# First block's up-projections from rounded parts, their weights split on GpSimd beside the Fourier sums, and the grouped queries turned inside the attention

## The chip, the cores and the metric

One core of a Trainium2 chip runs the whole program. The metric is device time in microseconds (us), the median of the runs. Engines are called PE (TensorE), DVE (VectorE), ACT (ScalarE), POOL (GpSimd) and SP (SyncE, which here only issues DMAs).

## The reference, cut to what matters

The model is two blocks in a row. The change touches only the first, `first_block`, a two-layer transformer over 512 tokens with a context of 256 tokens that is updated beside it in layer 0 and only read in layer 1. This is what is computed around the change:

```
p_x = h_x @ w_in            # columns: c_kv 256 | k_r 32 | k_g 128 | v_g 128 | f_in 512 | c_q 256 | q_g 512 | gates 3072
y_f = real(fft2(f_in in 4 groups of 128 features, over tokens and features)) @ w_fo
k_nope = rms_norm(c_kv) @ w_uk      # 256 -> 8 heads x 64
v_m    = rms_norm(c_kv) @ w_uv      # 256 -> 8 heads x 64
q_m    = rms_norm(c_q)  @ w_uq      # 256 -> 8 heads x (64 + 32)
k_r, k_g, q rope part, q_g: rotated by position (x1*cos - x2*sin, x1*sin + x2*cos)
y_m = attend(q_m, [k_nope, k_r], v_m) @ w_mo      # latent heads
y_g = attend(rms_norm(q_g), rms_norm(k_g), v_g) @ w_go   # 8 grouped heads on 2 key heads
```

Here c_kv and c_q are called latents, and the products with w_uq, w_uk and w_uv are the up-projections. Layer 0 has 768 tokens with queries (six tiles of 128), layer 1 only 512 (four tiles); keys and values are always six tiles.

## The kernel before, in words

Nearly every large product is made from rounded parts: an operand x is split into hi (x rounded to fp32r, a type that PE multiplies in one pass) and lo (x - hi, rounded too), and a product is three fp32r matmuls, hi*hi + hi*lo + lo*hi (`parts`). The up-projections are an exception: they multiply plain f32, which is one matmul in the code and two PE records in the trace.

Per layer, the order around the change is: `project` (w_in, PE, ending in a barrier of all engines), `fourier`, `latents`, `up`, `attend`, `gated`.

- `fourier` (L943): for each of N groups (N = 8 in layer 0, 4 in layer 1) PE makes two sums against the cosine and sine tables (L970), ACT copies them out (L1002, L1003), PE transforms the features (L980) and ACT copies that (L1009). Beside it DVE runs `prepare_vector` (L1073): sums of squares (L1035 squares, L1036 reduces, L1037 scales), then a wait for one ACT square root (L1017, issued after the fourth group's sums), the inverse root, the scaling of c_kv and c_q (L1088, L1089) and the turn of k_r (L1042 to L1047). POOL does nothing. A barrier ends it.
- `latents`: 24 transposes (20 in layer 1) on PE (L1122), ACT copies them with a gain to the f32 tile CTT (L1137). A second barrier ends it.
- `up`: PE makes two groups of 384 columns per query tile and one of 512 per key tile (L1191), each of two f32 matmuls; ACT copies them (L1202, L1201). DVE writes constant rows and columns (L1264, L1217, L1218), scales k_g and q_g (L1099 to L1103), turns k_g and q_g (x 128x128 and x 128x512 instructions of `turn`, L1042 to L1047), then turns the latent queries and signals `q_turned`. POOL copies k_r into the keys (L1232).
- `attend`: a prologue of transposed pieces, running maxima and the six value tiles of w_uv (L1436, two f32 matmuls each), with three small matmuls ahead of each item (L735), then a loop over steps g (7 per head in layer 0, 6 in layer 1, 16 heads). In a step PE makes a maximum's scores (L1382), the scores (L1412), transposes (L1369) and the values (L1429). The queues are written out by hand: PE's next maximum waits until DVE has taken the one before (`m_taken`, L1546); ACT takes the exponential (L1482); the rounding of p is ACT's (L1486), or DVE's in steps where `on_dve(g)` holds (L1558); POOL makes p_lo (L1603) in order of g; DVE makes the lo parts of pieces (L1536), which PE's next piece waits for.

PE's first instruction of the attention waits for all of ACT's copies, for `q_turned` and for POOL's `ones_ready`.

Of the kernel before, what the change touches and what calls it, by code (L numbers as in the profile page):

```python
# [19 lines left out]
P = 128  # L20
# [88 lines left out]
def build(nc, A, out):  # L109
    ctx = ExitStack()  # L110
    with ctx:
# [57 lines left out]
        CTT = view(at_ft + 4 * T, 4, T)  # L169
# [80 lines left out]
        q_turned = signal("q_turned")  # L250
        r_ready = signal("r_ready")
# [691 lines left out]
        def fourier(nt):  # L943
# [4 lines left out]
            N = len(groups)  # L948

# [7 lines left out]
            with block() as b:  # L957
                @b.sync
                def _(sp):
                    sp.wait_ge(hi_stored.sem, hi_stored.n)  # L960

# [31 lines left out]

                @b.scalar
                def _(act):
# [15 lines left out]

                    for i in range(N + 1):
# [10 lines left out]
            evac_done.n += 3 * N  # L1023

# [48 lines left out]
        def prepare_vector(b, nt, nq):  # L1073
# [6 lines left out]
            def _(dve):  # L1080
# [10 lines left out]
                turn(dve, kr, kr[:, :, 0:16], kr[:, :, 16:32], rope[:, :, 0:16], rope[:, :, 16:32], tmp4(XT, 16))  # L1091

        def grouped_heads(dve, nt, nq):
# [10 lines left out]
            for heads, src in ((KVH, kg), (H, qg)):  # L1104
                for t in range(0, XT, 2):
                    two = src[:, t:t + 2]
                    turn(dve, src, two[:, :, :, 0:32], two[:, :, :, 32:64],
                         bc(rope[:, t:t + 2, 32:64], 2, heads), bc(rope[:, t:t + 2, 64:96], 2, heads),
                         tmp4(2, heads, 32, places=places))


        def transposes(jobs, stores=()):


            with block() as b:
                @b.tensor
                def _(pe):
                    for n, (srcs, evs) in enumerate(jobs):
                        pe.wait_ge(evac_done.sem, evac_done.n + n - 3)
                        for i, src in enumerate(srcs):  # L1120
                            w = src.shape[1]
                            last = pe.transpose(ps[0:w, 2 * (n % 4) + i // 4, (i % 4) * P:(i % 4 + 1) * P], src,  # L1122
                                                ident[:, :])
                        last.then_inc(mm_done.sem, 1)

                @b.scalar
                def _(act):
                    for n, (srcs, evs) in enumerate(jobs):
                        act.wait_ge(mm_done.sem, mm_done.n + n + 1)

                        if before := sum(a < n and a % 2 == n % 2 for a, _, _ in stores):
                            act.wait_ge(tile_stored[n % 2].sem, tile_stored[n % 2].n + 16 * before)
                        for dst, (r0, r1), (c0, c1), gain in evs:
                            src = ps[r0:r1, 2 * (n % 4):2 * (n % 4) + 2, :].rearrange("p a b -> p (a b)")[:, c0:c1]
                            last = (act.activation(dst, src, ACT.Copy) if gain is None
                                    else act.activation(dst, src, ACT.Copy, scale=gain) if isinstance(gain, float)
                                    else act.activation(dst, src, ACT.Identity, scale=gain))  # L1137
                        last.then_inc(evac_done.sem, 1)

                @b.sync  # L1140
                def _(sp):
                    for after, dram, sbuf in stores:
                        sp.wait_ge(evac_done.sem, evac_done.n + after + 1)
                        sp.dma_start(dram, sbuf).then_inc(tile_stored[after % 2].sem, 16)
                    if stores:
                        for i in range(2):
                            sp.wait_ge(tile_stored[i].sem, tile_stored[i].n + 16 * sum(a % 2 == i for a, _, _ in stores))
            mm_done.n += len(jobs)
            evac_done.n += len(jobs)
            for a, _, _ in stores:  # L1150
                tile_stored[a % 2].n += 16


        def latents(nt, nq):

            jobs = []
            for j in range(4):
                n, col = (nt, j * P) if j < 2 else (nq, CQ_COL + (j - 2) * P)
                jobs.append(([P1[:, t, col:col + P] for t in range(n)],
                             [(CTT[:, j, 0:n * P], (0, P), (0, n * P), gcol[:, j:j + 1])]))  # L1160
            transposes(jobs)

# [6 lines left out]
        def up(nt, nq):  # L1169


            n, parts, issue = streams[at_stream[0]]
            at_stream[0] += 1
            uq, uk = slot(0, 2, 768), slot(0, 2, 512, 1536)
            groups = []
            for t in range(nq):
                for h in range(2):
                    groups.append(([(CTT[:, 2 + k, t * P:(t + 1) * P], uq[:, k, h * 384:(h + 1) * 384]) for k in range(2)],
# [2761 lines left out]
```

## Time and profile before

| | us |
|---|---|
| median of 3 runs | 3225.23 (3224.36 to 3227.88) |
| the profiled execution, its own time | 3226.79 |
| its span in the trace | 3225.5 |
| layer 0: up-projections on PE, first start to end | 223.8 to 249.8 |
| layer 1: up-projections on PE, first start to end | 1597.3 to 1618.2 |

Times inside the profile are counted from the start of the span. PE is a pipeline: the pace of matmuls is the distance of their starts, not the length of one record. A row in square brackets at its end tells how long the engine was idle before it and which instruction ended that.

### The profile page before, as it was taken

How to read it: one execution, taken by the hardware profiler on the slowest of the kernel's cores; microseconds unless marked ns; L12 is line 12 of the kernel's file. 1: busy time of each engine (PE TensorE's matmuls, PEld its weight loads, DVE VectorE, ACT ScalarE, POOL GpSimd, SP SyncE). 2: the span in 40 equal slices, each digit the busy share in tenths (PEclk: the TensorE clock that was granted, in tenths of full speed). 3: DMA queues.
4: the chain of work that ended last, by engine and by line, in shares of the span. 5: the costliest groups of instructions: out<-in, count | busy, mean ns of one | idle time of the engine just before them, and what ended most of it. 6: DMA issues, size and time to landing. Idle time of an engine off the chain costs nothing.

```text
span 3225.5 us, 39070 instructions
## 1 busy us (share of the span) xinstructions
PE 3051.8 (95%) x15672; PEld 2481.0 (77%) x15672; DVE 2048.1 (63%) x3044; ACT 1069.3 (33%) x1870; POOL 901.1 (28%) x676
## 2 busy tenths in 40 slices
PE   8999989999999999999999999999998988899889
PEld 4977767888578888879767677588887977787777
DVE  4756876555665555575568755565767586767675
ACT  3135773000142111123247600232224126832274
POOL 2003776454210000002048867400002031342021
PEclk9999999999999999999999999999999999999999
DMA  7501013443321211105110266432221321012200
GB/s 235 178 23 30 8 33 98 111 112 108 131 79 53 79 53 66 65 27 171 40 30 24 60 178 167 150 122 105 105 81 57 98 82 53 14 59 98 76 34 27
DMA packets 206932, 267.80 MB, mean 83 GB/s; under 512 B 29360, under 2 KB 133760, under 8 KB 206112
## 3 DMA queue, kind: packets, MB, share of 16 engines
q1 hardware_dynamic: 204672, 265.30, 25.5%
q8 instruction: 124, 2.03, 0.3%
q14 instruction: 56, 0.46, 0.1%
q10 hardware_dynamic: 2080, 0.01, 0.0%
HBM read 254.65 MB, written 10.52 MB: 82 GB/s over the span
## 4 chain that ended last, share of the span: by engine, by line
PE 36%; DVE 7%; ACT 3%; issue 2%; POOL 1%; DMA 1%; SPq 0%; DVEq 0%; ACTq 0%; POOLq 0%
PE ps L382 15%; PE ps L2137 5%; PE ps L2147 5%; PE ps L2659 2%; PE ps L1429 2%; PE ps L1412 2%; PE ps L1382 1%; PE ps L735 1%; PE ps L1191 1%; PE ps L3335 1%; DVE stat L677 1%; DVE w_lo L414 0%; DMA U<-w_o_dram 0%; PE ps L1369 0%; PE ps L3202 0%
## 5 line engine op out<-in xcount | busy, mean ns | idle before, releaser
L809 POOL TENSOR_TENSOR ht_lo<-HT,ht_hi 128x1024 fp32r<-128x1024 f32 x26 | 65.2, 2512 | 962.3 <-DVE X L730 580.8
L2137 PE MATMUL ps<-ht_hi,w_hi 128*128 128x512 f32 (+1 forms) x832 | 285.0, 343 | 6.0 <-DVE ht_lo L792 4.1
L2137 PE MATMUL ps<-ht_lo,w_hi 128*128 128x512 f32 (+1 forms) x832 | 283.8, 341 | 0.0
L2137 PE MATMUL ps<-ht_hi,w_lo 128*128 128x512 f32 (+1 forms) x832 | 283.8, 341 | 0.0
L2147 PE MATMUL ps<-w_hi,a_hi 128*128 128x512 f32 x640 | 250.9, 392 | 4.3 <-DVE a_lo L2275 4.3
L2147 PE MATMUL ps<-w_hi,a_lo 128*128 128x512 f32 x640 | 249.8, 390 | 0.0
L2147 PE MATMUL ps<-w_lo,a_hi 128*128 128x512 f32 x640 | 249.8, 390 | 0.0
L382 PE MATMUL ps<-w_lo,ht_hi 128*128 128x320 f32 (+2 forms) x800 | 244.7, 306 | 0.0
L615 DVE SCALAR_TENSOR_TENSOR U<-U,stat 128x512 f32<-128x512 f32 x224 | 221.6, 989 | 12.9 <-DMA U<-w_ada_dram 3.1
L1603 POOL TENSOR_TENSOR p_lo<-ring,p_hi 128x512 fp32r<-128x512 f32 x156 | 200.3, 1296 | 87.3 <-DVE p_hi L1558 65.0
L382 PE MATMUL ps<-gate_ht_hi,gate_w_hi 128*128 128x512 f32 (+1 forms) x576 | 211.1, 366 | 5.6 <-issue 5.3
L2197 ACT ACTIVATE U<-ps 128x512 f32<-128x512 f32 (+1 forms) x104 | 51.3, 498 | 471.2 <-PE ps L2137 455.8
L382 PE MATMUL ps<-ht_lo,gate_w_hi 128*128 128x512 f32 (+1 forms) x576 | 204.4, 355 | 0.0
L382 PE MATMUL ps<-gate_ht_hi,w_lo 128*128 128x512 f32 (+1 forms) x576 | 204.3, 355 | 0.0
L1766 ACT ACTIVATE U<-ps,bgate 128x512 f32<-128x512 f32 (+1 forms) x72 | 44.5, 618 | 465.5 <-PE ps L382 365.3
L2137 PEld LDWEIGHTS ps<-ht_hi,w_hi 128*128 128x128 f32 x832 | 158.7, 191 | 25.3 <-DVE ht_lo L792 4.5
L2137 PEld LDWEIGHTS ps<-ht_lo,w_hi 128*128 128x128 f32 x832 | 158.7, 191 | 18.0 <-issue 0.2
L2137 PEld LDWEIGHTS ps<-ht_hi,w_lo 128*128 128x128 f32 x832 | 158.7, 191 | 17.4
L2288 DVE TENSOR_TENSOR ring<-ps,U 128x512 f32<-128x512 f32 x140 | 96.3, 688 | 117.1 <-PE ps L2147 117.1
L382 PE MATMUL ps<-project_w_hi,ht_hi 128*128 128x320 f32 (+1 forms) x512 | 158.4, 309 | 7.1 <-DVE w_lo L414 3.6
L2273 DVE TENSOR_TENSOR U<-U 128x512 f32<-128x512 f32 (+1 forms) x104 | 60.9, 586 | 163.7 <-ACT U L2197 162.8
L2279 DVE TENSOR_TENSOR w_lo<-ring,w_hi 128x4096 fp32r<-128x4096 f32 (+1 forms) x32 | 133.0, 4156 | 38.8 <-ACT w_hi L2204 38.8
(456 smaller groups left out, 8181.6 us busy)
## 6 DMA issues: line engine op xcount, KB each, us to landing
ring<-w_dram SPq DMA_DIRECT2D x30, 2048.0 KB, 7.8
U<-w_ada_dram SPq DMA_DIRECT2D x80, 512.0 KB, 3.7
ring<-w_in_dram SPq DMA_DIRECT2D x48, 512.0 KB, 6.5
ring<-w_in_dram SPq DMA_DIRECT2D x8, 1280.0 KB, 6.1
ring<-a_w_in_dram SPq DMA_DIRECT2D x8, 1280.0 KB, 6.5
U<-w_ada_dram SPq DMA_DIRECT2D x4, 2048.0 KB, 15.2
hi_scratch<-ht_hi SPq DMA_DIRECT2D x2, 3072.0 KB, 9.0
gate_ht_hi<-hi_scratch SPq DMA_DIRECT2D x8, 768.0 KB, 4.4
```

What stands on the lines that cost most here:

```text
L382: last = pe.matmul(ps[0:lhsT.shape[1], bank, 0:cols], lhsT, rhs, start=(k == 0), stop=(k == len(pairs) - 1))
L615: ins = dve.scalar_tensor_tensor(acc, w, by, acc, ALU.mult, ALU.add)
L809: pool.tensor_tensor(HT_LO[:, :, tokens], HT[:, :, tokens], HT_HI[:, :, tokens].bitcast(F32), ALU.subtract).then_inc(ht_ready.sem, 1)
L1412: last = pe.matmul(o, lhsT, rhs, start=(n == 0), stop=(n == len(pairs) - 1))
L1429: last = pe.matmul(o, lhsT[:, t, :], rhs[:, c], start=(n == 0 and t in (0, XT) and t == (XT if j == 6 else 0)), stop=(n == 2 and t == NT - 1))
L1603: pool.tensor_tensor(PL[g % PB][:, :], PF[g % PB], PH[g % PB][:, :].bitcast(F32), ALU.subtract).then_inc(p_split.sem, 1)
L2137: last = pe.matmul(ps[:, g % 4, 0:c1 - c0], lhsT, rhs, start=(k + j == 0), stop=(k == KD - 1 and j == 2))
L2147: last = pe.matmul(ps[:, 4 + z % 4, :], lhsT, rhs, start=(start and j == 0), stop=(stop and j == len(pairs) - 1))
L2273: dve_chain.link(dve, dve.tensor_tensor(r, r, r, ALU.mult))
L2279: dve.tensor_tensor(W_LO[s][:, w], ring[s][:, w], W_HI[s][:, w].bitcast(F32), ALU.subtract).then_inc(split[s].sem, 1)
L2288: dve_chain.link(dve, dve.tensor_tensor(PROD[h], ps[:, 4 + z % 4, :], G_ROWS[:, 0 if t < XT else 1, h * 512:(h + 1) * 512], ALU.mult))
L2659: last = pe.matmul(ps[:, self.banks[i * XT + t], :], lhsT, rhs, start=(k == self.order[0] and n == 0), stop=(k == self.order[-1] and n == 2))
```

## The change

- `fourier` ends without a barrier, and so does `latents`; the square root moves ahead of the fourth group's sums where N is 4 (layer 1).
- While the Fourier sums run, POOL splits the three weights in seven pieces of 128x512, a rounding multiply and a subtract each.
- DVE scales c_q before c_kv and signals each, so that PE may transpose the two c_q latents first.
- ACT copies the transposed latents to a rounded tile (CTT_HI) and DVE makes CTT_LO from the PSUM and CTT_HI. The constant rows and columns are written ahead of this, once PE's last Fourier sums are done.
- The up-projections, those of the values in the prologue too, are three fp32r matmuls per f32 one.
- The turn of the grouped queries leaves `up`: half of it is done by DVE at the end of step 1 and half at the end of step 4 of the attention; PE waits for both before the first grouped head's piece.

```diff
-            with block() as b:
-                @b.sync
-                def _(sp):
-                    sp.wait_ge(hi_stored.sem, hi_stored.n)
+            with block(False) as b:
...
+                @b.gpsimd
+                def _(pool):
+                    one = cst[:, 1:2].to_broadcast([P, 512])
+                    pool.wait_ge(mm_done.sem, mm_done.n)
+                    pool.wait_ge(hi_stored.sem, hi_stored.n)
+                    _, parts, _ = streams[at_stream[0]]
+                    done = 0
+                    for slot_index, at, hi in ((0, 0, UQ_HI), (0, 1536, UK_HI), (1, 0, UV_HI)):
+                        pool.wait_ge(ring_full[slot_index].sem, ring_full[slot_index].n + 16 * parts)
+                        flat = hi[:, :, :].rearrange("p k n -> p (k n)")
+                        for q in range(0, flat.shape[1], 512):
+                            w = ring[slot_index][:, at + q:at + q + 512]
+                            pool.tensor_tensor(flat[:, q:q + 512], w, one, ALU.mult).then_inc(up_rounded.sem, 1)
+                            done += 1
+                            pool.wait_ge(up_rounded.sem, up_rounded.n + done)
+                            pool.tensor_tensor(LO[slot_index][:, at + q:at + q + 512], w, flat[:, q:q + 512].bitcast(F32),
+                                               ALU.subtract).then_inc(up_split.sem, 1)
...
                     for i in range(N + 1):
+                        if i == 3 and root_first:
+                            roots()
                         if i < N:
                             sums(i)
-                        if i == 3:
-                            act.wait_ge(dve_done.sem, dve_done.n + 1)
-                            act.activation(ROOT[:, 0:72], RS[:, 0:72], ACT.Sqrt).then_inc(act_done.sem, 1)
+                        if i == 3 and not root_first:
+                            roots()
                         if i:
                             transform(i - 1)
...
-                dve.tensor_tensor(ckv, ckv, bc(RS[:, 0:nt], 2, 256), ALU.mult)
-                dve_chain.link(dve, dve.tensor_tensor(cq, cq, bc(RS[:, 6:6 + nq], 2, 256), ALU.mult))
+                dve.tensor_tensor(cq, cq, bc(RS[:, 6:6 + nq], 2, 256), ALU.mult).then_inc(latents_scaled.sem, 1)
+                dve.tensor_tensor(ckv, ckv, bc(RS[:, 0:nt], 2, 256), ALU.mult).then_inc(latents_scaled.sem, 1)
...
+        def turn_queries(dve, nt, nq, t):
+
+            spare = [view(at_ot + 4096 + i * S, S) for i in range(4)]
+            turn_heads(dve, grouped(nt, nq)[1], H, t, spare, heads_turned)
...
                 @b.vector
                 def _(dve):
+                    dve.wait_ge(mm_done.sem, sums_done)
                     for i in range(HB - 1):
                         ones_row(dve, i)
...
+                    for n, (_, j, cols) in enumerate(jobs):
+                        dve.wait_ge(evac_done.sem, evac_done.n + n + 1)
+                        src = ps[:, LATENT_BANKS[n]:LATENT_BANKS[n] + 2, :].rearrange("p a b -> p (a b)")[:, 0:cols]
+                        dve.scalar_tensor_tensor(CTT_LO[:, j, 0:cols], src, gcol[:, j:j + 1],
+                                                 CTT_HI[:, j, 0:cols].bitcast(F32), ALU.mult,
+                                                 ALU.subtract).then_inc(latents_split.sem, 1)
...
+                        if g in (0, 2, 4):
+                            pe.wait_ge(latents_split.sem, latents_split.n + 2 + g // 2)
+                        if g in (0, 2 * nq):
+                            pe.wait_ge(up_split.sem, up_split.n + (5 if g else 3))
...
+            turned_at = {1: 0, 4: 2}
...
+                        if h == H and i == 0:
+                            pe.wait_ge(heads_turned.sem, heads_turned.n + len(turned_at))
...
+                        if g in turned_at:
+                            turn_queries(dve, NT, nq, turned_at[g])
...
```

## Rows read from the trace of the kernel before

**Rows 1.** The page's first part: busy time of each engine, its share, instructions.

```profile
PE 3051.8 (95%) x15672; PEld 2481.0 (77%) x15672; DVE 2048.1 (63%) x3044; ACT 1069.3 (33%) x1870; POOL 901.1 (28%) x676
```

**Rows 2.** Chain that ended last, layer 1: start us, us, what.

```profile
1597.30 20.87 PE ps L1191 x56
...
1628.98 1.72 PE ps L1436 x4
```

**Rows 3.** Timeline of PE: start, us, engine line, instruction [idle before, releaser].

```profile
219.17 2.81 PE L1122 MATMUL ps<-ident,U 128*128 128x128 f32 x24 [0.73 <-PEq L135]
223.78 2.50 PE L1191 MATMUL ps<-ring,U 128*128 128x384 f32 x7 [1.80 <-PEq L135]
...
250.72 0.91 PE L735 MATMUL ps<-ident 128*128 128x128 f32 x6 [0.92 <-ACT U L1201]
...
1592.04 4.04 PE L1122 MATMUL ps<-ident,U 128*128 128x128 f32 x20 [3.46 <-PEq L135]
...
1622.09 0.91 PE L735 MATMUL ps<-ident 128*128 128x128 f32 x6 [3.94 <-issue]
```

**Rows 4.** Timeline of PE: pace of fp32r matmuls, 512 columns, then 384.

```profile
500.30 0.39 PE L382 MATMUL ps<-ht_lo,gate_w_hi 128*128 128x512 f32 x1
...
501.69 0.39 PE L382 MATMUL ps<-ht_lo,gate_w_hi 128*128 128x512 f32 x1
...
2880.01 0.33 PE L382 MATMUL ps<-w_lo,b_last 128*128 128x384 f32 x1
...
2880.88 0.33 PE L382 MATMUL ps<-b_w_hi,b_first 128*128 128x384 f32 x1
```

**Rows 5.** Timeline of DVE beside the Fourier sums, layer 0, then layer 1.

```profile
190.47 1.76 DVE L1035 TENSOR_TENSOR U<-U 128x1536 f32<-128x1536 f32 x1
192.26 1.75 DVE L1036 TENSOR_REDUCE stat<-U 128x6 f32<-128x1536 f32 x1
...
208.79 0.60 DVE L687 RECIPROCAL stat<-stat 128x72 f32<-128x72 f32 x1 [1.38 <-ACT stat L1017]
...
1586.02 0.60 DVE L687 RECIPROCAL stat<-stat 128x72 f32<-128x72 f32 x1 [4.58 <-ACT stat L1017]
...
1597.15 1.35 DVE L1264 TENSOR_SCALAR k_hi<-cst 1x768 fp32r<-1x768 f32 x2 [5.50 <-PEq L135]
...
1600.08 1.09 DVE L1099 TENSOR_TENSOR U<-U,stat 128x768 f32<-128x768 f32 x1
```

**Rows 6.** Timeline of DVE: first instruction of the grouped queries' turn, then of the next.

```profile
238.42 0.69 DVE L1042 TENSOR_TENSOR X<-U,rope 128x512 f32<-128x512 f32 x1
...
246.14 0.42 DVE L1042 TENSOR_TENSOR U<-U,rope 128x256 f32<-128x256 f32 x1
```

**Rows 7.** Timeline of POOL in the gates' stage: a weight's split, first alone.

```profile
554.70 1.04 POOL L1780 TENSOR_TENSOR gate_w_hi<-ring,cst 128x512 fp32r<-128x512 f32 x1
555.82 1.29 POOL L1784 TENSOR_TENSOR w_lo<-ring,gate_w_hi 128x512 fp32r<-128x512 f32 x1
...
566.77 1.62 POOL L1784 TENSOR_TENSOR w_lo<-ring,gate_w_hi 128x512 fp32r<-128x512 f32 x1
```

**Rows 8.** Timeline of DVE in the same stretch, and beside POOL at 2484.

```profile
562.68 9.41 DVE L615 SCALAR_TENSOR_TENSOR U<-U,stat 128x512 f32<-128x512 f32 x6
...
573.33 6.32 DVE L615 SCALAR_TENSOR_TENSOR U<-U,stat 128x512 f32<-128x512 f32 x8
...
2484.19 1.29 DVE L677 BATCH_NORM_STATS2 stat<-X 128x6 f32<-128x512 f32 x2
```

**Rows 9.** Timeline of DVE in the attention of layer 0, steps 1 to 5.

```profile
289.11 0.27 DVE L1551 CAST max_rows<-ps 6x128 fp32r<-6x128 f32 x1
...
290.99 0.96 DVE L1546 TENSOR_REDUCE U<-ps 128x1 f32<-128x768 f32 x1 [1.27 <-PE ps L1382]
```

**Rows 10.** Busy time by stretch: us, PE, PEld, DVE, ACT, POOL, granted clock.

```profile
1592.00:1596.00 4.00, 3.96 (x20) 3.83 (x20) 0.00 (x0) 2.18 (x3) 0.00 (x0) 0.57 0.00 0
```

**Rows 11.** Timeline of PE in the attention of layer 0, step 4.

```profile
292.22 0.53 PE L1382 MATMUL ps<-k_hi,q_hi 96*128 96x512 f32 x2
```

More of the change, by code:

```diff
@@ L1103, in grouped_heads, with turn_heads, latents @@
                 dve_chain.link(dve, dve.tensor_tensor(src, src, gains, ALU.mult))
[L1104 to L1115, printed above, removed]
+            for t in range(0, XT, 2):
+                turn_heads(dve, kg, KVH, t, places)
+        def turn_heads(dve, src, heads, t, places, done=None):
+            two = src[:, t:t + 2]
+            turn(dve, src, two[:, :, :, 0:32], two[:, :, :, 32:64],
+                 bc(rope[:, t:t + 2, 32:64], 2, heads), bc(rope[:, t:t + 2, 64:96], 2, heads),
+                 tmp4(2, heads, 32, places=places), done)
+        def turn_queries(dve, nt, nq, t):
+            spare = [view(at_ot + 4096 + i * S, S) for i in range(4)]
+            turn_heads(dve, grouped(nt, nq)[1], H, t, spare, heads_turned)
+        def latents(nt, nq, sums_done):
+            jobs = []
+            for j in (2, 3, 0, 1):
+                n, col = (nt, j * P) if j < 2 else (nq, CQ_COL + (j - 2) * P)
+                jobs.append(([P1[:, t, col:col + P] for t in range(n)], j, n * P))
+            with block(False) as b:
                 @b.tensor
                 def _(pe):
-                    for n, (srcs, evs) in enumerate(jobs):
+                    for n, (srcs, _, _) in enumerate(jobs):
+                        pe.wait_ge(latents_scaled.sem, latents_scaled.n + 1 + n // 2)
                         pe.wait_ge(evac_done.sem, evac_done.n + n - 3)
                         for i, src in enumerate(srcs):
-                            w = src.shape[1]
-                            last = pe.transpose(ps[0:w, 2 * (n % 4) + i // 4, (i % 4) * P:(i % 4 + 1) * P], src,
-                                                ident[:, :])
+                            last = pe.transpose(ps[:, LATENT_BANKS[n] + i // 4, (i % 4) * P:(i % 4 + 1) * P], src, ident[:, :])
                         last.then_inc(mm_done.sem, 1)
@@ L1127, in _ @@
                 def _(act):
-                    for n, (srcs, evs) in enumerate(jobs):
+                    act.wait_ge(hi_stored.sem, hi_stored.n)
+                    for n, (_, j, cols) in enumerate(jobs):
                         act.wait_ge(mm_done.sem, mm_done.n + n + 1)
[L1131 to L1138, printed above, removed]
@@ L1148, in transposes @@
+            latents_scaled.n += 2
             mm_done.n += len(jobs)
             evac_done.n += len(jobs)
[L1150 to L1161, printed above, removed]
+        LATENT_BANKS = (6, 0, 2, 4)
@@ L1236, in up @@
             for s in range(2):
[L1237 removed]
+                ring_full[s].n += 16 * pieces
+            up_split.n += 7
+            latents_split.n += 4
             mm_done.n += len(groups)
@@ L1434, in up_values @@
                         past(pe, evac_done, v_evac, t - 2)
-                        for k in range(2):
-                            last = pe.matmul(ps[:, 5 + t % 3, :], CTT[:, k, t * P:(t + 1) * P], uv[:, k, :], start=(k == 0),
-                                             stop=(k == 1))
+                        tokens = slice(t * P, (t + 1) * P)
+                        pairs = [pair for k in range(2) for pair in parts(CTT_HI[:, k, tokens], CTT_LO[:, k, tokens],
+                                                                          UV_HI[:, k, :], UV_LO[:, k, :])]
+                        for k, (lhsT, rhs) in enumerate(pairs):
+                            last = pe.matmul(ps[:, 5 + t % 3, :], lhsT, rhs, start=(k == 0), stop=(k == len(pairs) - 1))
                         last.then_inc(mm_done.sem, 1)
                     pe.wait_ge(evac_done.sem, v_evac)
+                    pe.wait_ge(up_split.sem, up_split.n)
                     pe.wait_ge(q_turned.sem, q_turned.n)
```

80 lines of the change are left out of this document (51 added, 29 removed).

## The prediction

> **What bounds the kernel now.** I read the page's first part first: PE is busy 95% of the span, DVE 63%, POOL 28% [rows 1]. So an edit pays where it shortens PE's work or a wait of PE, and costs where it makes PE wait. The chain of waits through the stage [rows 2] shows PE on the up-projections for 20.87 us in layer 1, and later value tiles of 1.72 us each. The timeline of PE [rows 3] gives the waits: 1.80 us ahead of the up-projections and 0.92 us behind them in layer 0; 3.46 us ahead of the transposes, and 3.94 us behind the up-projections in layer 1. The barriers and DVE's turns stand behind these. The timelines of DVE and POOL tell what they can take on.
>
> **Part 1, three fp32r matmuls for one f32.** The value tile's two f32 matmuls of 512 columns take 1.72 us, 0.86 each [rows 2]. Six fp32r starts of 512 columns span 1.39 us, 0.23 each, and five of 384 columns 0.87 us, 0.174 each [rows 4]. Layer 0 has 12 groups of 384 and 6 of 512, six matmuls each: 72 x 0.174 + 36 x 0.23 = 20.8 us, against 223.8 to 249.8 = 26.0. Layer 1 has 8 and 6: 48 x 0.174 + 36 x 0.23 = 16.6, against 20.9. In each prologue six value tiles go from 1.72 to 6 x 0.23 = 1.38: 2.0 us a layer, 4.1 in both. ACT and DVE work beside those tiles with some slack, so I count it fully; at worst it is nothing.
>
> **Part 2, the start of the up-projections.** Without any disturbance: PE's work for the Fourier part of layer 0 ends at 219.17 - 0.73 = 218.4 [rows 3], the transposes follow at once, ACT needs about 0.8 per latent, and DVE writes the constants after the last sums (2.9 us, the distance of the two rows at 1597.15 and 1600.08 [rows 5]), then the lo parts (0.96 each, as a reduce of 768 from PSUM takes [rows 9]). Two are ready at 222.1, so PE starts 1.7 us earlier than now. In layer 1 the square root comes right after DVE's sums, which end at 1586.02 - 4.58 = 1581.4 [rows 5]; the root is at about 1582.4 and DVE runs 3.4 us earlier than now: turn of k_r done at 1588.2, constants 1591.2, two lo parts of 0.69, PE starts at 1592.6, 4.7 us earlier.
>
> But POOL now runs 14 instructions of 128x512 beside DVE's squares. In the gates' stage the same pair takes 1.04 and 1.29 us alone, and the subtract 1.62 when DVE works on two SBUF operands [rows 7]; DVE's instruction takes 9.41/6 = 1.57 then and 6.32/8 = 0.79 once POOL is idle [rows 8]. They take turns: DVE holds for its elements (1536 take 1.76 us and 512 take 0.69 [rows 5, 6], so 1.04 ns each, 0.53 us for 512), POOL for the rest of the 1.57, about 1.03. Walking the queues in layer 0 with these holds, each of the four squares waits for the POOL instruction in flight and POOL's next waits for the square: DVE's sums end 1.8 us late if the small scalings between (L1037) do not wait, 6.4 us late if they do. No row shows such a small one under contention. The reduces (1.75 us [rows 5]) I take as free, like the statistics of 1.29 us for two beside a busy POOL [rows 8].
>
> The Trainium skill (VectorE: DVE Perf Modes, The perf-mode tier table) gives a scalar operation in f32 two elements a cycle from SBUF and a reduce only one; SBUF — State Buffer, SBUF: two separate sides, says that a DVE instruction in such a mode, or with two SBUF inputs against a GpSimd one that reads SBUF, holds a shared pair of ports exclusively. By that rule the small scalings wait too, and the later ends below would hold; this trace shows the taking of turns, not the small ones.
>
> Late sums cost twice: DVE is late for the latents, and ACT waits at the root, so the last Fourier groups slip (up to 3 us in layer 0; in layer 1 the root is ahead of the fourth sums). Layer 0: PE starts the up-projections at 222.9 (scalings free) to 225.2 (all wait); I take 224.1, 0.3 later than now. Layer 1: 1597.4 to 1598.7; I take 1598.0, 0.7 later than now. POOL itself is done by 214 and 1590, ahead of its use. Bounds for this part: -6.4 to +3 us together.
>
> **Part 3, the end of the up-projections.** The turn of grouped queries leaves DVE's queue: 238.42 to 246.14, 7.7 us [rows 6]. DVE then ends about 1 to 3 us ahead of PE and ACT in both layers, so PE's wait behind the up-projections is ACT's last copy, 0.9 us as now in layer 0 [rows 3]. Attention starts at 224.1 + 20.8 + 0.9 = 245.8 in layer 0, against 250.7: -4.9. In layer 1 PE is idle for some 4 us before the up-projections. After its idle time of 3.46 us the granted clock was 0.57 over four us, a time at 1.2 instead of 2.4 GHz [rows 10], so I add 1.0: 1598.0 + 16.6 + 0.9 + 1.0 = 1616.5, against 1622.1: -5.6.
>
> **Part 4, the turns in the attention.** Twelve DVE instructions of 128x512 a layer, in two blocks of 7.7 / 2 = 3.85 us. Behind the first (end of step 1) wait DVE's rounding of step 4, then the first maximum of head 2, now at 290.99 after 1.27 us of idleness [rows 9]; PE's next maximum, now at 292.22 [rows 11], waits for it. Alone the block would run 289.4 to 293.1; the first instruction meets POOL's p_lo, so 294.0; rounding, maximum: 295.4. PE stands 3.2 us. The second block comes while the maxima of head 2 go on and POOL has a backlog of p_lo and value splits: about half of its instructions wait for one of POOL's (1.57 instead of 0.62), so 6.4 us; PE's maximum two steps on starts 9.2 us later than now in all. Layer 1, the same walk: first stall 2.75, then POOL soon waits for DVE's rounding of step 7 and the block is 5.4 us: 7.9 in all. Without contention the walk gives 5.7 + 4.9 = 10.6 instead of 17.1. PE is the bound afterwards and does not win it back. The least is 9, two times 7.7 less DVE's idle time of some 3 us a layer; the most, each of 24 instructions behind a POOL one: 24 x 1.57 = 37.7, less 5.4, 32.3. I take 17.1, as the trace shows POOL at p_lo there. A stall of 4 to 6 us also drops the clock: one such time more in layer 0, 3.4 us at half pace, 1.7. In layer 1 it replaces the one that now follows the idle 3.94.
>
> **The sum.** -4.9 - 5.6 - 4.1 + 17.1 + 1.7 = +4.2 us. Against the profiled execution's own 3226.79 that is 3231.0; that execution lies 1.56 above the median, so 3229.4 for the median. Memory traffic changes nowhere; SP's loads for the gates follow PE's last up-projection and have the whole attention to land.
>
> **Rivals.**
> A, no taking of turns matters: parts 2 to 4 undisturbed. Layer 0's attention starts at 222.1 + 20.8 + 0.9 = 243.8 (-6.9), layer 1's at 1610.1 (-12.0), prologues -4.1, attention +10.6: -12.4, 3212.8. For it: small and PSUM instructions are not slowed anywhere. Against it: rows 7 and 8.
> B, turns in the Fourier stage but not in the attention, since POOL, waiting for DVE's roundings, runs out of p_lo: -14.6 + 10.6 + 1.7 = -2.3, 3222.9. It decides if POOL has no work in the second block.
> C, slower: each turn instruction waits for POOL. -14.6 + 32.3 + 3.4 (two drops more) = +21, 3246. The place is step 4 of each layer, and it decides from the point where POOL has six instructions queued there.
> D, all of DVE's small scalings wait and the root holds ACT, so that Fourier ends 3 us late in both layers and up starts at 225.2 and 1601: 5 us less gain, 3234.
> That the new matmuls are no faster than the old would need a pace that rows 4 contradict; then the gain of part 1 (13.6 us) is lost. I give it nothing.
>
> **Chances.** Forecast 0.45 (its own range 3225 to 3234), A 0.17, B 0.20, C 0.08, D 0.10. About 0.2% (6.5 us) is what a measurement here can tell from no change, so faster is below 3218.8 and slower above 3231.7. Faster: A, and part of B and of walks that miss DVE slack: 0.26. Slower: C, most of D, a third of the forecast: 0.32. Same: 0.42. Range for 8 in 10: 3213 to 3240, from A to part of the way to C.
>
> **What would show it.** Right: in the changed trace PE's up-projections last near 20.8 and 16.6 us; squares of 1536 on DVE stay 1.76 but start late; the root at 1586 or later; PE idle 3 us at step 4 and 4 to 6 us at step 6 of each attention, ended by DVE's L1546; turn instructions of step 4 near 1.6 us each where p_lo runs. Wrong: turn instructions all 0.69, DVE's sums ending at 207 and 1581, or PE not standing behind `m_taken`. The prediction fails most likely by the size of the attention's stalls.

## The result, and the profile after

The changed kernel takes 3234.32 us (median of 10 runs, 3232.66 to 3236.80), the kernel before 3227.06 us (10 runs, 3224.36 to 3231.30) on the same chip. The ratio is 1.0024, 95% interval [1.0016, 1.0032]: slower by 7.7 us, just past the 0.2% from which the prediction speaks of a change. The forecast was 3229.4 with a range of 3213 to 3240. So the time lies in the range, 4.9 us above the forecast, and on the slower side of the bound, which had a chance of 0.32; "same" had the largest, 0.42. The kernel before is 1.8 us longer here than in the three runs that the forecast started from, so as a difference 7.3 us stand against the forecast's 4.2. Ratios here and below leave out one run, of experiment 4, which took 4298 us at a mean granted clock of 0.65. The profiled execution took 3236.71 us, its span is 3235.4 us at a mean granted clock of 0.985; the span of before was 3225.5, so the two traces differ by 9.9 us.

The page's first part of the changed kernel, which answers to [rows 1]:

```profile
PE 3049.0 (94%) x15760; PEld 2503.5 (77%) x15760; DVE 2065.6 (64%) x3052; ACT 1068.1 (33%) x1870; POOL 947.9 (29%) x704
```

PE is busy 2.8 us less, and the span is longer by 9.9: PE's waits grew by 12.7 us. The busy time hides a second part. Three matmuls for one should save PE 13.6 us by part 1, and the mean granted clock fell from 0.989 to 0.985 of the span, an estimated 13 us lost at half pace. DVE has 17.5 us and POOL 46.8 us more work.

**PE around the up-projections.** Timeline of PE of the changed kernel, layer 0, then layer 1, answering to [rows 3] (start, us, instruction, [idle before, what ended it]):

```profile
222.49 0.44 PE L1233 MATMUL ps<-uq_hi,ctt_hi 128*128 128x384 f32 x1 [1.59 <-DVE ctt_lo L1189]
...
244.15 0.94 PE L745 MATMUL ps<-ident 128*128 128x128 f32 x6 [0.69 <-ACT U L1245]
...
1602.76 0.69 PE L1233 MATMUL ps<-uq_hi,ctt_hi 128*128 128x384 f32 x1 [3.58 <-DVE ctt_lo L1189]
...
1605.80 0.52 PE L1233 MATMUL ps<-uq_hi,ctt_hi 128*128 128x384 f32 x1
...
1609.33 0.33 PE L1233 MATMUL ps<-uq_hi,ctt_hi 128*128 128x384 f32 x1
...
1623.06 0.94 PE L745 MATMUL ps<-ident 128*128 128x128 f32 x6 [0.69 <-ACT U L1245]
```

Layer 0's up-projections run from 222.49 to 244.15 - 0.69 = 243.5: 21.0 us instead of 26.0. Layer 1's take 19.6 instead of 20.9, since up to about 1609 they are at half pace (records of 0.52 us that start 0.32 apart, against 0.33 and 0.174). Both starts stand behind `ctt_lo`, the small part of the latents, which is new work of DVE. The busy time by stretch shows the clock (us, PE, PEld, DVE, ACT, POOL, granted clock):

```profile
1600.00:1602.00 2.00, 0.00 (x0) 0.00 (x0) 2.00 (x6) 0.25 (x1) 2.00 (x6) 1.00 0.00 0
1602.00:1604.00 2.00, 1.24 (x4) 1.24 (x5) 2.00 (x4) 0.00 (x0) 0.17 (x1) 0.53 0.00 0
...
1606.00:1608.00 2.00, 2.00 (x8) 2.00 (x7) 1.97 (x2) 0.49 (x1) 0.00 (x0) 0.50 0.00 0
```

Before that, from 1594.2 on, PE had only 2.6 us of transposes between waits of 1.79 and 0.57 us; then it is idle for 3.58 us with DVE busy all the time, and runs at 1.2 GHz. Against a pace of 0.174 us a matmul that costs 19.6 - 16.6 = 3.0 us.

**DVE beside the split.** Timeline of DVE of the changed kernel in layer 1, answering to [rows 5]:

```profile
1573.30 2.03 DVE L1067 TENSOR_TENSOR U<-U 128x1536 f32<-128x1536 f32 x1
1575.36 1.75 DVE L1068 TENSOR_REDUCE stat<-U 128x6 f32<-128x1536 f32 x1
...
1588.54 1.15 DVE L1069 TENSOR_SCALAR stat<-stat 128x32 f32<-128x32 f32 x1
1589.73 0.98 DVE L1117 TENSOR_SCALAR grow<-grow 128x64 f32<-128x64 f32 x1
...
1592.12 0.97 DVE L699 TENSOR_TENSOR stat<-stat 128x72 f32<-128x72 f32 x1
1593.12 1.27 DVE L700 TENSOR_SCALAR stat<-stat 128x72 f32<-128x72 f32 x1
1594.43 0.23 DVE L701 TENSOR_TENSOR stat<-stat 128x72 f32<-128x72 f32 x1
```

The small instructions that meet a GpSimd one take 0.97 to 1.27 us here, where those that meet none take 0.17 to 0.23. They do take turns. The prediction says that no row shows this; the trace of before does have one, in a stage that the change doesn't touch. DVE's timeline, without and with a GpSimd instruction beside it (one of POOL's runs from 2976.32 to 2978.05):

```profile
2658.08 0.18 DVE L2583 TENSOR_SCALAR stat<-stat 128x24 f32<-128x24 f32 x1
2977.66 0.44 DVE L2583 TENSOR_SCALAR stat<-stat 128x24 f32<-128x24 f32 x1
```

The sums and their scalings end at 1590.7, 17.5 us after they began, against some 13.9 before. Of the 3.6 us more the four squares have 1.0 and the small instructions 2.6. The chain that ended last now runs through all of these on DVE, and then:

```profile
1597.64 0.89 PE ps L1165 x6
1598.55 1.17 DVE k_hi L1304 x2
1601.39 1.33 DVE ctt_lo L1189 x2
1602.76 19.63 PE ps L1233 x84
```

The line to see is the one at 1598.55: constants for the keys' spare rows, which PE doesn't need before the attention, stand ahead of `ctt_lo`.

**The attention.** Timeline of PE of the changed kernel, layer 0, then layer 1; in the kernel before the longest wait in the same two stretches is 0.47 us:

```profile
284.33 0.50 PE L1472 MATMUL ps<-p_hi,v_hi 128*128 128x512 f32 x1 [1.29 <-POOL p_lo L1651]
286.73 0.59 PE L1425 MATMUL ps<-k_hi,q_hi 96*128 96x512 f32 x2 [1.44 <-issue]
297.09 0.98 PE L1425 MATMUL ps<-k_hi,q_hi 96*128 96x512 f32 x2 [6.19 <-issue]
...
1662.06 0.59 PE L1425 MATMUL ps<-k_hi,q_hi 96*128 96x512 f32 x2 [2.74 <-issue]
1671.20 0.98 PE L1425 MATMUL ps<-k_hi,q_hi 96*128 96x512 f32 x2 [3.38 <-issue]
```

The longest wait, 6.19 us, ends when DVE takes its maximum at 296.04, and that one stands behind the second block of the turn. DVE's and POOL's timelines:

```profile
289.35 0.68 DVE L1074 TENSOR_TENSOR U<-U,rope 128x512 f32<-128x512 f32 x1
289.96 1.77 DVE L1075 TENSOR_TENSOR U<-U,rope 128x512 f32<-128x512 f32 x1
291.65 1.48 DVE L1076 TENSOR_TENSOR U<-U,rope 128x512 f32<-128x512 f32 x1
293.05 1.74 DVE L1077 TENSOR_TENSOR U<-U,rope 128x512 f32<-128x512 f32 x1
294.82 0.69 DVE L1078 TENSOR_TENSOR U<-U 128x512 f32<-128x512 f32 x1
...
296.04 0.95 DVE L1592 TENSOR_REDUCE U<-ps 128x1 f32<-128x768 f32 x1
```

```profile
289.51 1.66 POOL L1651 TENSOR_TENSOR p_lo<-ring,p_hi 128x512 fp32r<-128x512 f32 x1 [0.36 <-DVE p_hi L1604]
291.13 1.44 POOL L1667 TENSOR_TENSOR v_lo<-U,v_hi 128x384 fp32r<-128x384 f32 x1
292.54 1.70 POOL L1651 TENSOR_TENSOR p_lo<-U,p_hi 128x512 fp32r<-128x512 f32 x1
```

Three of six instructions wait for one of POOL's, and the block lasts 6.7 us. It works the other way round too: in the first block POOL's `p_lo` at 280.65 takes 3.62 us, and PE's wait of 1.29 us at 284.33 is for it.

**Where the 9.9 us are.** The same instructions of both traces, lined up; each number is the shift of the changed trace against the one before:

| place | layer 0 | layer 1 |
|---|---|---|
| start of the up-projections | -1.3 | -0.15 (the trace is 5.6 late by then) |
| start of the attention | -6.57 | +0.97, that is -4.6 in this stage |
| first stall (ahead of it) | -8.62 | -1.98 |
| behind both stalls and the clock | +3.09 | +8.36 |

So layer 0 gives 6.57 + 2.05 us and pays 11.7; layer 1 gives 4.6 + 2.95 and pays 10.3. What is paid has two parts. The stalls themselves shift the trace by 3.1 and 6.4 us in layer 0 and by 2.9 and 3.6 in layer 1, 16.0 in all. The other 6 us come between and behind them, most of it at half pace: 2.2 in layer 0 (granted clock 0.57 from 294 to 302) and 3.9 in layer 1 (0.72 from 1662 to 1668, 0.57 from 1670 to 1678; 1.00 in the kernel before from 1655 to 1670). All this makes 3.1 + 2.8 = 5.9 us. The rest, 2.5 us between the layers and 1.5 behind, lies in parts that the change doesn't touch. The largest piece is a shift of 1.6 us between 1385 and 1430, where the granted clock is 0.89 instead of 0.96; why it falls there isn't shown.

### The profile page after: what moved, and what is told of

Its sections match the earlier page's. It is cut to its first block, busy times and chain, and to the rows that moved or that the text cites. A ratio compares the mean times of both kernels' runs of the same rounds, so it can differ in the third digit from the quotient of the medians.

```text
span 3235.4 us, 39254 instructions
## 1 busy us (share of the span) xinstructions
PE 3049.0 (94%) x15760; PEld 2503.5 (77%) x15760; DVE 2065.6 (64%) x3052; ACT 1068.1 (33%) x1870; POOL 947.9 (29%) x704
## 3 DMA queue, kind: packets, MB, share of 16 engines
q8 instruction: 125, 2.05, 0.3%
## 4 chain that ended last, share of the span: by engine, by line
PE 76%; DVE 12%; ACT 5%; issue 3%; POOL 2%; DMA 2%; SPq 0%; DVEq 0%; ACTq 0%; POOLq 0%
PE ps L392 30%; PE ps L2186 13%; PE ps L2196 11%; PE ps L1472 4%; PE ps L1455 3%; PE ps L1950 3%; PE ps L2708 2%; PE ps L1425 2%; DVE stat L687 1%; PE ps L1233 1%; PE ps L745 1%; PE ps L1412 1%; PE ps L3384 1%; DVE X L740 1%; DMA U<-w_ada_dram 1%
## 5 line engine op out<-in xcount | busy, mean ns | idle before, releaser
L2186 PEld LDWEIGHTS ps<-ht_hi,w_lo 128*128 128x128 f32 x832 | 158.7, 191 | 17.5
```

What stands on the lines that cost most here:

```text
L2186: last = pe.matmul(ps[:, g % 4, 0:c1 - c0], lhsT, rhs, start=(k + j == 0), stop=(k == KD - 1 and j == 2))
```

## The experiments

All are timed against the kernel before, on the same chip as it; a ratio of 1.0024 is that of the changed kernel. Experiments are compared with each other by these ratios. Each edit is against the changed kernel where nothing else is said.

**1. The turns back in the up-projections' stage.**

```
-            for t in range(0, XT, 2):
-                turn_heads(dve, kg, KVH, t, places)
+            for heads, src in ((KVH, kg), (H, qg)):
+                for t in range(0, XT, 2):
+                    turn_heads(dve, src, heads, t, places)
...
-            turned_at = {1: 0, 4: 2}
+            turned_at = {}
```

> The changed kernel with the turn of the grouped queries back in the up-projections' DVE queue, and none in the attention; all else as changed. Theory (the turns cost the attention, the rest gains): in the changed kernel's trace the attention loses 11.7 us in layer 0 and 10.3 in layer 1 against before; these 22.0 us go. DVE is then the last ahead of the attention: it ends the up-projections' stage at 239.8 + 0.4 + 7.7 = 247.9 instead of 240.2 and holds PE, which started at 244.15, by some 3.8 us in layer 0, and by some 3 us in layer 1. Net -15 us against the changed kernel: 3219, about 8 below before. Rival (the loss in the attention comes from the earlier start or the new value tiles, not from the turns): 3230 or more, and PE still idle 6 us at the second maximum of head 2.

Measured: 3223.84 us, ratio 0.9994 [0.9986, 1.0003]; span 3222.6. All that the rest of the change won is used up in the up-projections' stage, where PE now waits for the turn that it is rid of in the changed kernel:

```profile
223.04 0.44 PE L1234 MATMUL ps<-uq_hi,ctt_hi 128*128 128x384 f32 x1 [1.57 <-DVE ctt_lo L1190]
248.78 1.62 PE L745 MATMUL ps<-ident 128*128 128x128 f32 x6 [4.77 <-DVE U L1079]
```

The stalls of the attention are gone, and the span is 12.8 us shorter than the changed kernel's. By the ratios it is 9.7 us less than the changed kernel, and the time is 5 us above what I expected. Lined up with the changed trace, the attentions give back 11.7 and 10.3 us, as expected. The stages ahead of them lose 6.1 and 5.7 us instead of 3.8 and 3: PE's start moves by 4.1 and 4.6 us, and behind these waits (4.77 and 5.25 us) the granted clock is 0.57 over eight us, which costs the rest. The turn thus costs in either place, about half as much here.

**2. The turns moved, alone.** Before's kernel with nothing but the turn at steps 1 and 4 of the attention (`turn_queries` and the wait on `heads_turned`).

> The kernel before, with nothing changed but the place of the grouped queries' turn: half at the end of step 1 and half at the end of step 4 of the attention. Theory: the stage before the attention hardly gets shorter (PE and ACT end at 250.4 in layer 0 anyway: -0.2; in layer 1 ACT ends at 1618.8 and its table load and the first pieces follow: -3), and the attention loses 11 and 10 us: +18 us, 3245. Rival (the turn's stall needs the changed stage in front of it): 3224 to 3230.

Measured: 3245.80 us, ratio 1.0057 [1.0043, 1.0071]; span 3248.2. The price of this part is confirmed: lined up with the kernel before, the attentions lose 12.4 and 8.1 us, 11 and 10 were expected. The stalls in layer 0 are of the same kind, two of them:

```profile
294.63 0.98 PE L1394 MATMUL ps<-k_hi,q_hi 96*128 96x512 f32 x2 [1.44 <-issue]
304.99 0.98 PE L1394 MATMUL ps<-k_hi,q_hi 96*128 96x512 f32 x2 [3.32 <-issue]
```

**3. The turns one by one in the prologue.** The twelve instructions of a layer's turn are handed out one at a time, one behind each of DVE's first twelve pieces of work in the prologue.

```
+                for t in range(0, XT, 2):
+                    ...
+                    yield dve.tensor_tensor(a, first, cos, ALU.mult)
+                    yield dve.tensor_tensor(c, second, sin, ALU.mult)
+                    ...
+                    turns = query_turns(dve, NT, nq)
...
+                        next(turns, None)
...
-                        if g in turned_at:
-                            turn_queries(dve, NT, nq, turned_at[g])
```

> The changed kernel with the 12 turn instructions put one by one behind the first 12 DVE instructions of the attention's prologue instead of in two blocks at steps 1 and 4. Theory (the price was made of one long block in front of a maximum that PE waits for, and of POOL's p_lo beside it): the prologue has 18 us of DVE idle time in 31 and POOL idle, so the turns fit; the attention's 22.0 us go and the prologues grow by 0 to 2 us: 3212 to 3216, 11 to 15 us below before. Rival (any DVE time ahead of a piece or maximum is PE's time): 12 x 0.6 = 7.2 us longer in each prologue, 3227.

Measured: 3217.18 us, ratio 0.9968 [0.9959, 0.9978]; span 3218.3. This beats both kernels, though it is 1 us above what I expected. The same twelve instructions a layer, and 18 us less than the changed kernel by the ratios. DVE's timeline shows how they lie there:

```profile
246.69 0.68 DVE L1156 TENSOR_TENSOR U<-U,rope 128x512 f32<-128x512 f32 x1
248.13 0.69 DVE L1598 TENSOR_TENSOR k_lo<-ps,k_hi 96x512 fp32r<-96x512 f32 x1 [0.76 <-ACT k_hi L1533]
248.74 0.68 DVE L1157 TENSOR_TENSOR U<-U,rope 128x512 f32<-128x512 f32 x1
```

In layer 0 eleven of the twelve are 0.67 or 0.68 us: POOL has nothing to do from 221 to 261.7, and DVE has gaps of up to 5.9 us between its other work. One, at 264.39 beside a GpSimd instruction, is 0.89. The prologue itself is 1.2 us longer in layer 0 and 1.8 in layer 1.

**4. One turn instruction a step, in the attention.** As in experiment 3, but one in each of steps 1 to 12 of the attention, where POOL is at work.

> Changed kernel, but the twelve instructions of the query turn are issued one by one, one behind DVE's first piece of work in each of the attention's steps 1 to 12, instead of six in a row at two steps. Theory of the block (DVE's total time costs nothing; what costs is six instructions in a row, 4.1 us, held further by GpSimd, ahead of a maximum that TensorE's next scores wait for): both stalls of about 3 and 7 us go, in both layers, some 15 to 19 us less than the changed kernel, 3217 +-4 us, as with the turns in the prologue. Rival (VectorE is short in the attention's first steps, so any turn that is there costs its own time, 8 us a layer): only the prologue's version is free, and this one is at 3226 to 3231.

Measured: 3221.46 us, ratio 0.9986 [0.9977, 0.9995]; span 3221.0. It is 12.3 us less than the changed kernel by the ratios, so most of the price was the row of six, not DVE's time. But 15 to 19 were expected, and the time is just above 3217 +-4. The rival is right in part: lined up with the changed trace the attentions give back only 7.1 and 6.1 of 11.7 and 10.3 us, so twelve single turns beside a busy POOL still cost about 4.5 us a layer. PE's waits in layer 0 show small stalls in place of the large ones:

```profile
288.29 0.59 PE L1439 MATMUL ps<-k_hi,q_hi 96*128 96x512 f32 x2 [0.61 <-issue]
...
299.94 0.47 PE L1439 MATMUL ps<-k_hi,q_hi 96*128 96x512 f32 x1 [1.61 <-issue]
```

**5. The split behind the sums.** So that POOL and DVE's squares don't meet.

```
+                    pool.wait_ge(dve_done.sem, dve_done.n + 1)
```

> The changed kernel, but GpSimd starts to split the weights only when DVE's sums of squares are done (it waits for the signal that the square root waits for). Theory (DVE and GpSimd take turns at SBUF): DVE's sums take 17.2 us again in layer 0 (18.3 now) and 13.9 in layer 1 (17.6 now), while the small instructions and the scalings behind them are slowed as much as now or more; PE's up-projections start 1 us earlier in layer 0 and 2 to 4 in layer 1: -3 to -5 us against the changed kernel, 3229 to 3231. Rival (the order of the two does not matter since all 14 instructions must pass before PE's use): within 1.5 us of the changed kernel.

Measured: 3250.89 us, ratio 1.0078 [1.0066, 1.0091]; span 3253.6. A clear miss, 20 us and more off. The sums did go back to their old length, 16.9 us in layer 0. But the split then met the work behind them; DVE's timeline in layer 0:

```profile
214.04 2.84 DVE L1121 TENSOR_TENSOR U<-U,stat 128x1536 f32<-128x1536 f32 x1
...
224.11 2.83 DVE L1305 TENSOR_SCALAR k_hi<-cst 1x768 fp32r<-1x768 f32 x2
...
229.44 3.78 DVE L1190 SCALAR_TENSOR_TENSOR ctt_lo<-ps,gcol,ctt_hi 128x768 fp32r<-128x768 f32 x4
```

```profile
231.42 0.69 PE L1234 MATMUL ps<-uq_hi,ctt_hi 128*128 128x384 f32 x1 [9.82 <-DVE ctt_lo L1190]
```

`ctt_lo` starts at 229.44 instead of 220.50, PE waits 9.82 us and then works until 237.6 at half clock, 0.32 us a matmul instead of 0.174. Layer 0 is 12.2 us later than in the changed kernel; layer 1, where PE waits 9.91 us for `ctt_lo`, adds another 6.7 us. I had taken DVE's queue behind the sums to have slack. It had none.

**6. The split without its remainders.** The subtraction is replaced by one more multiplication by the constant, so the weights' small parts are not what they should be; the number of instructions is the same.

```
-                            pool.tensor_tensor(LO[slot_index][:, at + q:at + q + 512], w, flat[:, q:q + 512].bitcast(F32),
-                                               ALU.subtract).then_inc(up_split.sem, 1)
+                            pool.tensor_tensor(LO[slot_index][:, at + q:at + q + 512], w, one,
+                                               ALU.mult).then_inc(up_split.sem, 1)
```

> Changed kernel in which GpSimd's subtraction of the rounded part is replaced by one more multiplication by the constant (1.04 us), so the small parts of the weights are not the remainders; 14 instructions stay. It takes away the GpSimd instruction that reads two large operands and leaves all else. Theory (the subtractions slow VectorE's two-operand and small instructions and are slowed by them: VectorE's sums 1.9 us in layer 0 and 3.7 in layer 1, the root 2 us in each): the sums and roots return to their length of the kernel before, some 8 to 9 us less than the changed kernel, 3226 +-3. Rival (what slows VectorE is any GpSimd instruction beside it): 3232 to 3234.

Measured: 3233.05 us, ratio 1.0024 [1.0014, 1.0033]. The rival holds: it isn't the two operands of GpSimd's subtraction. POOL's timeline in layer 1 (here L1013 and L1016 are the same operation with the same operands):

```profile
1573.60 1.04 POOL L1013 TENSOR_TENSOR uq_hi<-ring,cst 128x512 fp32r<-128x512 f32 x1 [80.16 <-PE ps L392]
1574.71 2.44 POOL L1016 TENSOR_TENSOR w_lo<-ring,cst 128x512 fp32r<-128x512 f32 x1
...
1579.22 2.02 POOL L1013 TENSOR_TENSOR uq_hi<-ring,cst 128x512 fp32r<-128x512 f32 x1
...
1586.15 3.17 POOL L1016 TENSOR_TENSOR w_lo<-ring,cst 128x512 fp32r<-128x512 f32 x1
```

DVE's square of 1536 runs from 1574.22 for 2.03 us, to 1576.25. POOL's instruction at 1574.71 waits for that end and then takes its 1.04 or a little less, to 1577.15. So the two take turns by whole instructions, whichever came first, and a time is what was left of the other's plus one's own, or up to 0.15 us less. The Trainium skill (SBUF — State Buffer, SBUF: two separate sides) says the same: the shared pair is "an exclusive lock, not a bandwidth split". The trace agrees. The section names only DVE operations in a two-port mode or with two SBUF inputs; the reduces have one input and stay at 1.75 us in every kernel, which agrees too.

**7. The value weight's pieces of the split behind POOL's copies** (the last two of seven, out of the root's way).

> Changed kernel, but the last two pieces of GpSimd's split (those of the value weight) are moved from the end of the Fourier stage to behind GpSimd's copies of the rotary keys, where GpSimd has nothing to do for 40 us. Theory (small VectorE instructions of the root beside a GpSimd subtraction take 1 us instead of 0.2): layer 0 loses one 0.92, one 0.96 and one 1.29 against 0.19, 0.2 and 0.2, some 1.5 to 2 us, layer 1 the like with 0.98, 0.97 and 1.27, some 2.5 us: 3230 +-3. The subtractions then lie beside the scaling of the grouped queries, which ends 4 us before the up-projections do. Rival (the root isn't on the path: nothing): 3234. Second rival (that scaling is slowed past the attention's start, as it was when the whole split was late): 3238.

Measured: 3236.31 us, ratio 1.0032 [1.0022, 1.0042]: the gain didn't come, and a loss isn't shown either, since the intervals overlap. The pieces moved away from the root and met the next DVE instructions in line, the constants ahead of `ctt_lo`:

```profile
218.51 1.19 DVE L1185 TENSOR_SCALAR v_lo<-cst 128x384 fp32r<-128x384 f32 x1
219.62 1.44 DVE L1184 TENSOR_SCALAR v_hi<-cst 128x384 fp32r<-128x384 f32 x1
```

These are 0.50 each in the changed kernel. PE's wait for `ctt_lo` grew from 1.59 to 2.86 us and the granted clock was 0.50 from 224 to 230, which together cost 4.1 us in layer 0. In layer 1 of the same trace the edit gave 4.0 us, 2.8 at the start and the rest in the clock. So the two nearly cancel. The profiled execution is the fastest of the seven, 6 us under their median, so it is not to be read for the total. My second rival had the wrong place for this order, the grouped queries' scaling; experiment 11 comes back to it.

**8. Both, turns in the prologue and late value pieces.**

> The two edits together, on the changed kernel: the query turns one by one in the attention's prologue, and the value weight's two pieces of the split behind GpSimd's copies. If they add: 3217 less 4 = 3213 +-3. If the second gives nothing: 3217.

Measured: 3215.15 us, ratio 0.9970 [0.9959, 0.9981], against 0.9968 without the second edit: nothing gained.

**9. The constants behind the latents.** Experiments 5 and 7 and the chain all pointed at the same place, so this swaps two parts of one DVE block:

```
+                    for n, (_, j, cols) in enumerate(jobs):
+                        ...
+                        dve.scalar_tensor_tensor(CTT_LO[:, j, 0:cols], src, gcol[:, j:j + 1],
                     for i in range(HB - 1):
                         ones_row(dve, i)
...
-                    for n, (_, j, cols) in enumerate(jobs):
-                        ...
```

> Changed kernel with one order altered on VectorE: the constants that it writes into the keys' and values' spare places (one 1.17 us, four of 0.4 to 0.5) come behind the four small parts of the latents instead of ahead of them. In the changed kernel TensorE waits 1.59 us in layer 0 and 3.58 us in layer 1 for those small parts, and the granted clock is at half from 1602 on. Theory (VectorE, not the Fourier sums, sets the start of the up-projections, through some 3 us of constants in front): start 1 to 1.6 us earlier in layer 0, 3 to 3.5 in layer 1, where the half clock (1.7 us) may go too: 3228 +-3. Rival (ScalarE's rounding of the latents is as late, so the order is worth nothing): 3234.

Measured: 3229.64 us, ratio 1.0009 [1.0000, 1.0017]: 4.8 us less than the changed kernel by the ratios, within what was expected. In layer 0 the start comes only 0.4 us earlier, since `ctt_lo` then waits for ACT (the rival, there). PE's start in layer 1:

```profile
1599.43 0.67 PE L1233 MATMUL ps<-uq_hi,ctt_hi 128*128 128x384 f32 x1
```

The wait of 3.58 us is gone. The profiled span, 3234.1, is only 1.3 us shorter than the changed kernel's: the trace gains 5.0 us at the up-projections of layer 1 and loses 3.1 again between 2900 and 3100, where the edit touches nothing and the granted clock is 0.97 instead of 0.99. The eleven timed runs carry the verdict here, not that one trace.

**10. Turns in the prologue, constants behind the latents.**

> The same order with the query turns one by one in the attention's prologue. If they add: 3217 less 6 = 3211 +-3; if VectorE's later constants reach the prologue: 3215.

Measured: 3212.61 us, ratio 0.9950 [0.9937, 0.9964]; span 3209.0, clock 0.990. They add. This is the fastest version, 0.5% under the kernel before and 0.7% under the changed one.

**11. All three.**

> The same two edits with the value weight's two pieces of the split behind GpSimd's copies. In the run with those pieces late and the old order they held VectorE's constants, 0.49 us becoming 1.19, ahead of the latents, and TensorE started later by 1.5 us in layer 0. With the constants behind the latents, whose small parts read PSUM and one SBUF operand, that cost should be gone and the earlier root of layer 1 be worth 1 to 2 us: 3209 +-3. Rival (the small parts of the latents are held too): 3213.

Measured: 3214.44 us, ratio 0.9961 [0.9948, 0.9973]. The late value pieces give nothing here either; the intervals of 10 and 11 overlap. In its trace PE does start the up-projections of layer 1 with a wait of 0.73 us and at full clock, 2.3 us earlier than in experiment 10. But the attention starts no earlier, at 1607.12 instead of 1606.93. Timeline of DVE, then of PE:

```profile
1591.04 1.45 DVE L1207 TENSOR_SCALAR v_lo<-cst 128x384 fp32r<-128x384 f32 x1
...
1607.12 1.62 PE L745 MATMUL ps<-ident 128*128 128x128 f32 x6 [4.34 <-DVE U L1079]
```

The late pieces of the split now meet the constants, which take 5.2 us instead of 2.1, and all of DVE's scalings and turns come behind. DVE's last turn ends the stage: PE waits 4.34 us for it, where experiment 10 has 1.33, and the granted clock is 0.50 from 1608 to 1612. So DVE's queue bounds both ends of this stage, and what the late pieces give at one they take at the other. That is the effect that the second rival of experiment 7 named: DVE's work for the attention ends too late.

## Why the prediction was right, and where it wasn't

**Part 1, three matmuls for one: right.** 21.0 us against 20.8 in layer 0, and 16.6 plus the clock in layer 1. The prologue gave 2.05 and 2.95 us against 2.0 each; the 0.9 more in layer 1 is half pace that is gone (granted clock 0.50 from 1624 to 1626 in the kernel before, 1.00 from 1623 to 1627 now).

**Part 2, the start: right in size, wrong in what sets it.** In layer 0 it came at 222.49, just ahead of the range's early end; in layer 1 at 1597.15 once the stage's own lateness of 5.6 is taken off, against 1598.0. In layer 0 the sums end some 2 us late, which looks like my case of free small scalings (1.8), but by luck: the four squares lost only 1.0 us, since two of them met no wait, and the small instructions the rest. They are not free, they only met little there: 0.34, 0.34, 0.17 and 0.19 us in layer 0, and 0.92 for the one of the gains (L1117). In layer 1 they take 0.34, 0.87, 0.17 and 1.15, then 0.98. The root's small ones cost 2.0 us in each layer, which the walk had left out; the root itself, less the lateness, is at 1585.1, a little ahead of my sign (1586). I had DVE's squares as the danger. What stood on the path in layer 1 were the constants, 2.9 us in my own walk, which I counted and never asked to be anywhere else; experiment 9 shows their price.

**Part 3, the end: right.** PE's wait behind the up-projections is 0.69 us (0.9 taken), ended by ACT. Layer 0 gained 6.57 us against 4.9, layer 1 4.6 against 5.6. The clock term for layer 1 was too small: 3.0 us measured, 1.0 taken. The half clock started with the up-projections, not ahead of them as in [rows 10].

**Part 4, the attention: right in mechanism and place, too small in the clock.** The stalls were 3.1 and 6.4 us in layer 0, where the walk gave 9.2 in all, and 2.9 and 3.6 in layer 1, where it gave 7.9: 16.0 against 17.1. The term that was mis-sized is the half pace behind them: some 6 us against 1.7. In layer 0 it was 2.2. In layer 1 the prediction put it at nothing, on the ground that it replaces the one behind the idle 3.94 us; it was 3.9 there, and the one replaced gave back only the 0.9 of part 1. Experiments 1 to 4 back the reason: without the blocks the stalls go (1), alone they cost what was said (2), and the same twelve instructions cost less than half as much one by one (4), and little where POOL is idle as well (3).

**The sum.** By the terms: -6.57 - 4.6 - 2.05 - 2.95 + 11.7 + 10.3 = +5.9 against +4.2 as put. That is so close because misses cancel: the attentions cost 3.2 us more than put, and what comes ahead of them gave 1.6 more. The other 4 us of the traces' difference lie in untouched parts. By the medians the change costs 7.3 us. The barriers, the place of the root and the three matmuls were not taken back one by one; their shares are read from the traces.

**The rivals.** A (no turns taken) and B (not in the attention) fall by the rows at 289.96 to 293.05. C fell too: of the 24 turn instructions nine are clearly held, at most three of a block of six. D named the small scalings and gave 3234, which is the time measured; as a difference it gives 9 us, and 7.3 lies between it and the forecast. It was right that they wait, but its way there, an up start 3 us late in both layers, didn't come. The agreement of its number is chance.

## What to carry to other kernels

Work moved off one path is free only if it is cut small enough for the gaps it is put into: twelve VectorE instructions in two rows of six cost 10 to 12 us a layer, the same twelve one by one beside a busy GpSimd about 4.5, and in gaps beside an idle one 1.2 to 1.8. A price for a stall needs the time at the lower clock behind it: here 6 us on 16. When a change adds a new input to a wait (here the latents' small parts), look at all that stands ahead of it in its engine's queue, also at what was harmless before; swapping 3 us of constants behind it was worth 5 us. And moving GpSimd work in time doesn't remove its turns with VectorE, it only chooses which instructions pay; a gain at the start of a stage is lost when the same queue also ends it.

## What the runs showed of the hardware

- VectorE and GpSimd take turns by whole instructions for operands in SBUF. A DVE operation of 0.20 us took 1.27 beside a GpSimd subtraction of 1.26, one of 0.68 took 1.77 beside a `p_lo` (1.28 alone), one of 1.76 took 2.84 beside a subtraction of 1.27 (experiment 5); GpSimd's of 1.27 took 4.26 behind a DVE square of 3.36. Reduces (1.75) and `ctt_lo`, which reads PSUM and SBUF (1.00, in experiment 7 beside the split too), kept their time. So did scalings of 128x1 in the kernel before (0.27 at 2872.11, with POOL busy from 2870.81 to 2874.6), while 128x6 and more were held.
- That one GpSimd operation is never seen slowed does not mean that it takes no part. In the changed kernel the rounding multiply is always 1.03 to 1.07 us and the subtraction 1.26 to 4.26; in experiment 5, where the same split begins later, one multiply takes 2.56, and experiment 6, with multiplies only, has 2.02 and 3.17 among them. The order in time picks who waits.
- TensorE's granted clock: after the idle 3.58 us of layer 1 it was 0.50 to 0.53 from 1602 to 1608, with PE busy all that time from 1602.76 on; after 9.82 us of idleness in experiment 5 the half pace also held from 231.4 to about 237.6. A wait of 1.59 us in layer 0 was followed by a clock of 1.00, one of 2.86 in experiment 7 by 0.50 from 224 to 230. The length of the wait alone doesn't set the price: in experiment 7 PE waits 3.59 us at the same place of layer 1, and the clock is 1.00 from 1601 to 1602 and 0.59 and 0.55 in the next two stretches of two us, then 1.00 again.
